# The two loads of a core's own tokens go out from ScalarE's queue in place of SyncE's

### Which function is being tuned?

```python
h = rms_norm(x, g_mix)
cb, cc, cx, q, k, v, gate_c, gate_a = split(h @ w_in)
conv_out = (cb * causal_depthwise_conv(cc * cx, conv_w)) @ w_conv_out
attn_out = sliding_window_sink_attention(rotary(q), rotary(k), v, sinks) @ w_attn_out
x = x + (sigmoid(gate_c) * conv_out + sigmoid(gate_a) * attn_out) @ w_o
g_act, up = split(rms_norm(x, g_ffn) @ w_gate_up)
x = x + (silu(g_act) * up) @ w_down
out = rms_norm(x, g_final)
```

### What was edited?

ScalarE issues the first half of the own tokens, then its small table, then the second half, and then comes to its square root. SyncE starts with four parts of the first chunk.

```diff
-            load_turned(h_f, xt_own_d, 0, xt_loaded)
-            load_weights(0, (0,))
-            load_turned(h_f, xt_own_d, 1, xt_loaded)
-            load_weights(0, range(1, 4))
+            load_weights(0, range(0, 4))
             load_turned(hp_f, xt_prev_d, 0, xt_prev_loaded)
...
+            def load_own(half):
+                act.dma_start(tiles(h_f, half), xt_own_d[half].rearrange("p (k t) -> p k t", t=P)
+                              ).then_inc(xt_loaded[half], 16)
+
+            load_own(0)
             act.dma_start(first_table[:], first_table_d).then_inc(first_table_loaded, 16)
+            load_own(1)
```

### Where does the old version spend its time?

The page is one execution under the profiler, slowest core; times in us unless marked ns, Lnnn a source line. Parts: engine busy times, 40 slices in busy tenths (PEclk is TensorE's granted clock), DMA queues, the critical chain, the costliest instruction groups (busy, mean ns, idle before and its releaser), DMA issues. The chain is left out here.

```text
span 248.5 us, 3444 instructions; the slowest of 8 cores (247.6 to 248.5 us)
## 1 busy us (share of the span) xinstructions
PE 239.4 (96%) x1320; PEld 190.6 (77%) x1320; DVE 212.9 (86%) x202; ACT 185.5 (75%) x201; POOL 7.5 (3%) x22
## 2 busy tenths in 40 slices
PE   7999999899999999999999999999999999999990
PEld 6888778577777778778888777888888887888880
DVE  2589498766999999999999979999979869879883
ACT  4669577668999999677767666997576686678923
POOL 0000310420000000000000000000000000000000
PEclk9999999999999999999999999999999999999997
DMA  6999999999999999999999999999999999999402
GB/s 134 311 310 326 336 319 343 346 317 336 322 323 346 310 353 328 355 315 351 326 346 338 347 327 336 340 346 324 326 340 346 339 343 343 338 338 335 158 1 84
DMA packets 12975, 77.02 MB, mean 310 GB/s; under 512 B 1568, under 2 KB 1824, under 8 KB 4256
## 3 DMA queue, kind: packets, MB, share of 16 engines
q1 hardware_dynamic: 12672, 76.48, 92.2%
q10 hardware_dynamic: 288, 0.34, 0.4%
HBM read 76.28 MB, written 0.52 MB: 309 GB/s over the span
## 5 line engine op out<-in xcount | busy, mean ns | idle before, releaser
L983 DVE TENSOR_TENSOR w_lo<-w_raw,w_hi 128x2048 fp32r<-128x2048 f32 (+2 forms) x74 | 157.0, 2148 | 15.9 <-ACT w_hi L718 12.5
L718 ACT ACTIVATE w_hi<-w_raw 128x2048 fp32r<-128x2048 f32 (+1 forms) x72 | 130.6, 1849 | 26.7 <-DMA w_raw<-in_w_stream 23.1
L373 PE MATMUL proj_ps<-w_hi,a_hi 128*128 128x512 f32 x160 | 45.1, 403 | 0.5 <-DVE u L1072 0.5
L373 PE MATMUL proj_ps<-w_lo,a_hi 128*128 128x512 f32 x160 | 43.2, 392 | 0.0
L373 PE MATMUL proj_ps<-w_hi,a_lo 128*128 128x512 f32 x160 | 43.1, 391 | 0.0
L373 PEld LDWEIGHTS proj_ps<-w_lo,a_hi 128*128 128x128 f32 x160 | 29.8, 188 | 7.3 <-DVE w_lo L983 1.0
L373 PEld LDWEIGHTS proj_ps<-w_hi,a_lo 128*128 128x128 f32 x160 | 30.0, 188 | 6.7 <-DVE a_lo L995 0.2
L373 PEld LDWEIGHTS proj_ps<-w_hi,a_hi 128*128 128x128 f32 x160 | 28.5, 188 | 7.7 <-issue 1.5
L393 PE MATMUL sum_ps<-w_hi,b_hi 128*128 128x512 f32 x44 | 17.3, 393 | 0.1
L393 PE MATMUL sum_ps<-w_hi,b_lo 128*128 128x512 f32 x44 | 17.2, 390 | 0.0
L393 PE MATMUL sum_ps<-w_lo,b_hi 128*128 128x512 f32 x44 | 12.3, 390 | 0.0
(11 more groups left out here) (166 smaller groups left out, 272.2 us busy)
## 6 DMA issues: line engine op xcount, KB each, us to landing
w_raw<-in_w_stream SPq DMA_DIRECT2D x68, 1024.0 KB, 21.9
w_raw<-in_w_stream SPq DMA_DIRECT2D x12, 256.0 KB, 8.1
h_f<-in_xt_own SPq DMA_DIRECT2D x2, 256.0 KB, 4.4
hp_f<-in_xt_prev SPq DMA_DIRECT2D x2, 256.0 KB, 8.2
u_t<-in_g_final SPq DMA_DIRECT2D x1, 512.0 KB, 21.6
out_tokens<-x SPq DMA_DIRECT2D x1, 256.0 KB, 2.2
out_tokens<-x ACTq DMA_DIRECT2D x1, 256.0 KB, 2.7
masks<-in_masks SPq DMA_DIRECT2D x1, 128.0 KB, 31.4
```

What stands on the lines that cost most here:

```text
L373: last = nc.tensor.matmul(out, st[:, k, :], weights[meets_low][:, cols(k)], start=(k == 0 and j == 0), stop=(k == KT - 1 and j == len(pass ...
L718: nc.scalar.activation(w_hi[i % HI_SLOTS][:, part], w_raw[i % RAW_SLOTS][:, part], ACT.Copy).then_inc(w_hi_ready, step)
L983: V.tensor_tensor(lo, raw, hi.bitcast(F32), ALU.subtract).then_inc(w_lo_ready, end - first)
```

### How fast was the old version?

| | |
|---|---|
| three executions | 268.65, 248.38 and 268.61 us, median 268.61 |
| the profiled execution | 250.27 us, its span 248.5 us |
| spans of the eight cores | 247.6 to 248.5 us, granted TensorE clock 0.992 to 0.997 |
| TensorE matmul busy | 239.4 us (96%) |
| VectorE busy | 212.9 us (86%) |
| ScalarE busy | 185.5 us (75%) |
| packets of the DMA queue of the weights | 92.2% of 16 engines' span |

### What did the forecast say?

The prediction took TensorE to set the pace, busy 239.4 of the 248.5 us span. It took 0.2 us of TensorE's waits from 248.4 us, giving 248.2 us, with a range of 247.0 to 249.8 us.

### Faster or slower?

New time over old: 1.0158, so slower.

The changed kernel is slower: the ratio to the kernel before is 1.0158, with a 95% interval of 1.0124 to 1.0192. It took 252.49 to 253.62 us beside 248.38 and 248.96 us. The ratio rests on two executions of the kernel before and four of the changed one.

What follows compares the result with a forecast made beforehand.

Steps and rivals of the forecast that it cites:

- my terms: Over the whole kernel: one gain of 0.2 us, a small part of TensorE's waits, taken from 248.4 us.
- The step that failed: At the kernel's start: the moved issues cost nothing on the path to the end, as TensorE's warm-up covers all waits.
- the same bytes pass the same engines: Weight stream from about 10 us on: stands where it stood, or up to 0.9 us ahead.
- ScalarE's slack: ScalarE before the first tokens at 4.00 us: 1.33 us of idle time holds two added issues of about 0.8 us.
- The other side: At the start: tokens land 3 us or more late, ScalarE then TensorE wait, about 250.5 us; over 2% slower 0.02.
- 0.2 us of gain: TensorE's waits of 0.7 us for weights and 0.5 us for the gated product: a small part won, 0.2 us.

### Why was the prediction wrong?

I forecast 248.2 us, close to no change, in a range of 247.0 to 249.8 us; the ratio was 1.0158 and the executions took 252.5 to 253.6 us.

**The main cause.** The own tokens and the small table on ScalarE's queue are in flight at the same time as four weight parts of 256 KB on SyncE's queue. The table, which held that queue alone before, lands 5.3 to 7.4 us after its issue in place of 3.1 to 4.1. TensorE needs it for the turning of the tokens in the middle of its warm-up: there it waits 1.7 to 3.8 us, and on most cores it runs the next ten matmuls slower than before. On core 4 the first matmul on weights started at 15.68 us in place of 10.23. That this wait, with the slow matmuls behind it, carries the loss was shown by taking it away. With the turning moved behind 20 warm-up matmuls, and all transfers left as in the changed kernel, the wait for the table was gone and the ratio to the kernel before was 0.9988 (0.9949 to 1.0028). Beside the same executions, a kernel that only put the table ahead of the tokens still waited 2.0 to 3.4 us, now for the tokens, and had 1.0064 (1.0029 to 1.0098). The mean span of the eight cores says it more clearly: 248.3 us for the kernel before and 248.4 us with the later turning, but 250.2 us with the table first and 250.1 us for the changed kernel itself, which ran on another chip beside 248.3 us as well. The other direction agrees, less cleanly: with the table held back in the kernel before, which held ScalarE too, TensorE waited 5.8 to 7.3 us and the ratio was 1.0206.

**The size** is less certain than the cause. The ratio of 1.0158 rests on two short executions of the kernel before, 248.4 and 249.0 us; beside 15 executions of the kernel before, at 250.2 to 253.6 us, the unaltered changed kernel had 1.0049 (1.0013 to 1.0085). Why the two were so short stays open. The rows that I read came from an execution of 250.27 us, and I added my terms to 248.4 us. Measured against 250.27 us, executions of 252.5 to 253.6 us are longer by 2.2 to 3.4 us. They lie outside the range on either base, as the range moved up by the same 1.9 us would end at 251.7.

**The step that failed** is the one that put the cost of the new order at nothing, as "nothing waits there that the warm-up doesn't cover". I treated the warm-up as one block of 24 matmuls that ends near 10 us whatever the loads do, and gave every load until then. But the turning of the tokens stands inside the block, behind the seventh matmul, and needs tokens and table. In the kernel before it began at 4.64 us, on core 4 about 0.8 us after the tokens and 0.6 us after the table, so the slack was under a microsecond and not six. In its place the runs show the wait of 1.7 to 3.8 us.

**Landing times.** I argued that the same bytes pass the same engines and so nothing moves. That holds for the sum and fails for the order. With the weights held back until the table was there, the table landed 2.5 to 2.9 us after its issue although the tokens stood ahead of it in the same queue; with the table put first, it came in time, and the splitting of the first tokens began at 6.8 to 8.1 us instead of 3.7 to 4.7. The page "DMA: Bandwidth & Descriptors" of the Trainium skill says, in the section on queues, rings and completion order, that each DMA engine takes turns between the queues it has work for; these landings agree with it in direction, since a transfer is delayed by what the other queue has in flight; how long the turns were, no run here shows. The turns did not give a small transfer a quick passage: issued alone in its queue at 3.4 to 4.3 us, with transfers of the other queue in flight, the table took 7.1 to 8.3 us.

**ScalarE's slack.** I expected its idle time to hold the two added issues, with its function table loaded near 3.25 us and the root done near 3.45. That was right but for the size: on core 4 they ended at 3.43 and 3.65 us, ahead of any tokens. It was no answer to the question.

**The other side.** I named tokens that land 3 us late and a chain through ScalarE to 250.5 us, with a chance of 0.02 for more than 2%. The lateness was real, 2.2 us on core 4 for the first tokens, but the path was another: with the turning moved, ScalarE's late split of the weights cost TensorE 0.2 us. That the sum of that case, 250.5 us, lies nearer to the measured times than my own is no credit to its path.

**What was given back.** I had counted on 0.2 us of gain from TensorE's later waits for weights and for the gated product. More came back, but only where TensorE was late: of 5.45 us on core 4, 1.9 had gone by the output projection, and of 4.47 us on core 0 1.0 went in the feed-forward stage. After its first matmul on weights the changed kernel needs 235.6 to 236.0 us on six cores, and the kernel before 237.0 to 238.2. The rest, 3.1 to 3.4 us of span, stayed on both.

### What carries over to other kernels?

Before moving a transfer to another queue, list what else that queue carries and who waits for it; here a table of 72 KB whose issue had moved by 0.4 us landed 2.6 to 4.5 us later. A warm-up covers a load only up to the first instruction in it that reads the load, so measure slack to that instruction, and put it as late in the warm-up as its readers allow. In these runs two queues spared issue time but shared the engines: give the bytes that are needed first a start without competition, or leave them at the head of the one queue. A ratio that rests on two executions of one kernel needs more of them before its size is believed.

### What did the runs show of the hardware?

The granted clock read 1.00 in all four windows of the first 16 us of core 4, while matmuls of 512 columns ran at two paces. The first seven took about 3.35 us, 0.48 us each, on nearly every core; those on weights start every 0.23 us. Behind a wait of 1.7 to 3.8 us the next ten took between 2.55 us (core 6 of the changed kernel, full pace at once) and 4.62 us (core 5, the slow pace almost throughout); without a wait, in the kernel before, they took 2.55 to 3.59 us. The two paces stand about one to two, as the clock's levels of 1.2 and 2.4 GHz do. The granted clock in these rows does not show the lower one, so that the clock sets the pace is argued here and not shown; the pace of equal matmuls is the number to read. The page "TensorE: Matmul & The Clock Gate" of the Trainium skill says, in its Part 1, that an idle or cold array runs at half rate until it has been busy; the durations of most cores agree with that, but the granted clock of the trace doesn't show it, and the cores differ: behind waits of 2.06 us (core 6) and 2.52 us (core 5) the ten took 2.55 and 4.62 us.
